# A decoder layer on eight cores: causal and band masks as products after the exponential instead of matmuls before it

## The diff under test

The two matmuls with triangles are gone. A new step `cut` stands in the order one score after its own, and multiplies the cut blocks of the exponentials by a triangle of zeros and ones: on POOL for the banded branch (`w`), on VectorE for the selected one (`s`). The value product waits for it. Three scores run ahead instead of two, and there are six tiles of exponentials. Three small buffers are shared to make room.

```diff
-    c["c_trile"] = np.where(k <= q, 0.0, NEG)
-    c["c_trigt"] = np.where(k > q, 0.0, NEG)
+    c["c_tri"] = np.concatenate([k > q, k <= q, k <= q], axis=1)
-NPT = 5
+NPT = 6
+AHEAD = 3
+CUTTER = {"w": ("pool", 0.002, 0.05), "s": ("dve", 0.00055, 0.12)}
+def triangles(stage, ci, k):
+    b = 4 * ci
+    cut = set()
+    for kt, lo, hi, col in pieces_of(stage, ci)[k]:
+        dg = kt - b
+        if dg >= 0:
+            cut.add((col + dg * 128 - lo, 1))
+        if stage == "w" and dg + 2 <= 3:
+            cut.add((col + (dg + 2) * 128 - lo, 0))
+    out = []
+    for c, what in sorted(cut):
+        if out and out[-1][0] + out[-1][2] == c and what == 1 and out[-1][2] == 128:
+            out[-1] = (out[-1][0], out[-1][1], 256)
+        else:
+            out.append((c, 128 * what, 128))
+    return out
 # attention_steps
                     out.append(("score", n, g, r, stage, k))
+                    cut()                          # the cut of the score before
+                    if stage != "c" and triangles(stage, ci, k):
+                        uncut.append(("cut", n, g, r, stage, k))
                     pend.append((n, g, r, stage, k, k == 0, k == len(ps) - 1))
-                    flush(2)
+                    flush(AHEAD)
 # planner
-            done = self.run("pe", width / 2400 + 0.055 * masks, self.get(*b), *ready)
+            done = self.run("pe", width / 2400, self.get(*b), *ready)
+        elif kind == "cut":
+            engine, per, fixed = CUTTER[st[4]]
+            took = sum(fixed + per * w for _, _, w in triangles(st[4], n % NCH_FULL, st[5]))
+            self.put(self.run(engine, took, self.get("exp", *st[1:])), "exp", *st[1:])
 # TensorE, score
-                    if stage != "c":
-                        for kt, lo, hi, col in ps:
-                            dg = kt - 4 * ci
-                            if dg >= 0:
-                                c0 = col + dg * 128 - lo
-                                mm = pe.matmul(bank[b][:, c0:c0 + 128], ident, tri[:, 0, :], start=False, stop=True)
-                            if stage == "w" and dg + 2 <= 3:
-                                c0 = col + (dg + 2) * 128 - lo
-                                mm = pe.matmul(bank[b][:, c0:c0 + 128], ident, tri[:, 1, :], start=False, stop=True)
 # VectorE (stage "s"); the same on POOL with pool.tensor_tensor and pool_cut (stage "w")
+                elif kind == "cut" and st[4] == "s":
+                    pt = PT[tok["PT", st[1:]]]
+                    dve.wait_ge(*tok["exp", st[1:]])
+                    for c0, m0, w in triangles(stage, n % NCH, k):
+                        a = dve.tensor_tensor(pt[:, c0:c0 + w], pt[:, c0:c0 + w], tri[:, m0:m0 + w], ALU.mult)
+                    a.then_inc(*up("dve_cut"))
+                    tok["exp", st[1:]] = at("dve_cut")
 # room
+        vcmpT = chot[0:64, 0:2, :]
-        rstd = sb("rstd", [128, 8 * NT], F32)
+        rstd = ss
-        hs = [sb(f"hs{i}", [128, 2, 64], F32) for i in range(2)]
+        hs = sb("hs", [128, 2, 64], F32)           # ScalarE waits until the other half was read
```

More of the change, by code:

```diff
@@ L59, in _consts @@
     q = np.arange(128)[None, :]
-    c["c_trile"] = np.where(k <= q, 0.0, NEG).astype(np.float32)
-    c["c_trigt"] = np.where(k > q, 0.0, NEG).astype(np.float32)
+    c["c_tri"] = np.concatenate([k > q, k <= q, k <= q], axis=1).astype(np.float32)
     E = np.zeros((32, S), np.float32)
@@ L124, in attention_steps, with cut @@
     pend = []
+    uncut = []
+    def cut():
+        out.extend(uncut)
+        uncut.clear()
     def flush(to):
@@ L140, in attention_steps @@
                     out.append(("score", n, g, r, stage, k))
+                    cut()
+                    if stage != "c" and triangles(stage, ci, k):
+                        uncut.append(("cut", n, g, r, stage, k))
                     pend.append((n, g, r, stage, k, k == 0, k == len(ps) - 1))
-                    flush(2)
+                    flush(AHEAD)
             if stage == "w":
+                cut()
                 flush(0)
                 out.append(("maskT", n, g))
+    cut()
     flush(0)
@@ L449, in step @@
             width = sum(hi - lo for _, lo, hi, _ in ps)
-            masks = 0
-            if stage != "c":
-                b0 = 4 * (n % NCH_FULL)
-                masks = sum((kt >= b0) + (stage == "w" and kt - b0 + 2 <= 3) for kt, _, _, _ in ps)
             b = self.bank("S")
@@ L465, in step @@
             self.put(done, "exp", *st[1:])
+        elif kind == "cut":
+            engine, per, fixed = CUTTER[st[4]]
+            ready = self.get("exp", *st[1:])
+            took = sum(fixed + per * w for _, _, w in triangles(st[4], n % NCH_FULL, st[5]))
+            self.put(self.run(engine, took, ready), "exp", *st[1:])
         elif kind == "pv":
@@ L675, in build @@
         sin = sb("sin", [128, CH], F32)
-        tri = sb("tri", [128, 2, 128], BF16)
+        tri = sb("tri", [128, 384], BF16)
         ovl = sb("ovl", [128, 4, 32], BF16)
@@ L702, in build @@
         kcmpT = sb("kcmpT", [128, 2, 128], BF16)
-        vcmpT = sb("vcmpT", [64, 2, 128], BF16)
         vcmp_aug = sb("vcmp_aug", [128, 2, 66], BF16)
@@ L741, in build @@
         rsd = [sb(f"rsd{i}", [128, 4], F32) for i in range(2)]
-        PT = [sb(f"PT{i}", [128, CH], BF16) for i in range(5)]
+        PT = [sb(f"PT{i}", [128, CH], BF16) for i in range(NPT)]
         hx = [sb(f"hx{i}", [128, 2, 64], F32) for i in range(2)]
-        hs = [sb(f"hs{i}", [128, 2, 64], F32) for i in range(2)]
+        hs = sb("hs", [128, 2, 64], F32)
         HT = [sb(f"HT{i}", [128, 2, 64], BF16) for i in range(2)]
@@ L769, in build @@
                  "act_ln", "act_proj", "act_rope", "act_cmp", "act_exp", "act_mask", "act_ret", "act_mix", "act_up",
-                 "dve_ln", "dve_rope", "dve_proj", "dve_cmp", "dve_branch", "dve_topk", "dve_ret", "dve_res",
+                 "dve_ln", "dve_rope", "dve_proj", "dve_cmp", "dve_branch", "dve_topk", "dve_ret", "dve_res", "pool_cut", "dve_cut",
                  "pool_up", "pool_ret", "pool_proj"]
@@ L1006, in pe_program @@
                                        q[:, lo:hi],
-                                       start=i == 0, stop=stage == "c", skip_group_check=True)
-                    if stage != "c":
-                        for kt, lo, hi, col in ps:
-                            dg = kt - 4 * ci
-                            if dg >= 0:
-                                c0 = col + dg * 128 - lo
-                                mm = pe.matmul(bank[b][:, c0:c0 + 128], ident, tri[:, 0, :], start=False, stop=True,
-                                               skip_group_check=True)
-                            if stage == "w" and dg + 2 <= 3:
-                                c0 = col + (dg + 2) * 128 - lo
-                                mm = pe.matmul(bank[b][:, c0:c0 + 128], ident, tri[:, 1, :], start=False, stop=True,
-                                               skip_group_check=True)
+                                       start=i == 0, stop=True, skip_group_check=True)
                     mm.then_inc(*up("pe_score"))
@@ L1302, in act_program @@
                     act.wait_ge(*tok["hx", n, kv])
-                    act.activation(hs[kv], hx[kv], AF.Exp, scale=-1.0).then_inc(*up("act_cmp"))
+                    if ("hs_read",) in tok:
+                        act.wait_ge(*tok["hs_read",])
+                    act.activation(hs, hx[kv], AF.Exp, scale=-1.0).then_inc(*up("act_cmp"))
                     tok["hs_e", n, kv] = at("act_cmp")
@@ L1307, in act_program @@
                     b, ready = tok["score", st[1:]]
-                    slot = slots % 5
+                    slot = slots % NPT
                     slots += 1
@@ L1518, in dve_program @@
                     dve.wait_ge(*tok["hs_e", n, kv])
-                    dve.tensor_scalar(hs[kv], hs[kv], 1.0, None, ALU.add).then_inc(*up("dve_cmp"))
+                    dve.tensor_scalar(hs, hs, 1.0, None, ALU.add).then_inc(*up("dve_cmp"))
                     dve.wait_ge(*at("dve_cmp"))
-                    dve.reciprocal(hs[kv], hs[kv]).then_inc(*up("dve_cmp"))
+                    dve.reciprocal(hs, hs).then_inc(*up("dve_cmp"))
                     dve.wait_ge(*at("dve_cmp"))
-                    dve.tensor_tensor(HT[kv], hx[kv], hs[kv], ALU.mult).then_inc(*up("dve_cmp"))
-                    tok["HT", n, kv] = at("dve_cmp")
+                    dve.tensor_tensor(HT[kv], hx[kv], hs, ALU.mult).then_inc(*up("dve_cmp"))
+                    tok["HT", n, kv] = tok["hs_read",] = at("dve_cmp")
                 elif kind == "cmp2":
@@ L1600, in dve_program @@
                     tok["branches", n] = tok["branch_last",] = at("dve_branch")
+                elif kind == "cut" and st[4] == "s":
+                    _, n, g, r, stage, k = st
+                    pt = PT[tok["PT", st[1:]]]
[4 more added lines that the diff above has]
+                    tok["exp", st[1:]] = at("dve_cut")
```

(10 more changed lines are left out.)

## The computation

```python
h = x + W_out(concat[NSA(heads A), Retention(heads B)])   # both read rmsnorm(x) @ W_in
y = h + W_down(relu(rmsnorm(h) @ W_up) ** 2)
# x: (16, 2048, 1024) float32; 8 query heads of 64, 2 key/value heads
# selected branch: top 8 blocks of 64 keys, a key counts if
mask = kpos <= tpos
# banded branch, window 256
wmask = (diff >= 0) & (diff < WINDOW) & (kpos >= 0)       # diff = query position - key position
p = softmax(where(mask, s, -1e30));  o = p @ v
```

## Where the time went without the edit

| | before |
|---|---|
| median of three runs | 2051.61 us |
| profiled execution | 2054.07 us |
| span of its slowest core | 2053.0 us |
| TensorE busy | 1830.7 us (89%) |
| VectorE busy | 1080.8 us (53%) |
| ScalarE busy | 1007.7 us (49%) |
| POOL busy | 448.3 us (22%) |
| chain that ended last: TensorE / VectorE / issue / DMA | 67% / 11% / 8% / 6% |
| mean granted TensorE clock, slowest core | 0.958 |

### One profiled run, no edit

One profiled execution on the slowest core, in us unless ns is written; L12 is line 12 of the kernel. 1 busy time (PEld: TensorE's weight loads), 2 busy tenths in 40 slices (PEclk: granted clock), 3 DMA queues, 4 the chain that ended last, 5 costly groups with the idle time before them and its releaser, 6 DMA issues.

```text
span 2053.0 us, 44654 instructions; the slowest of 8 cores (2030.1 to 2053.0 us)
## 1 busy us (share of the span) xinstructions
PE 1830.7 (89%) x13696; PEld 978.6 (48%) x13696; DVE 1080.8 (53%) x2585; ACT 1007.7 (49%) x2065; POOL 448.3 (22%) x423
## 2 busy tenths in 40 slices
PE   4647787999898999999989998989989998999799
PEld 2334334545554455545544455445554455555344
DVE  5457645574736356463657557464546526342322
ACT  3345434636753666546553446436564455554211
POOL 3121142223022321113111320214011230221122
PEclk9779888999999999999999999999999999999999
DMA  9977797979432544334453445324443334223442
GB/s 160 156 166 145 183 211 189 233 168 265 150 129 68 176 167 170 129 93 141 166 189 121 160 167 211 129 92 159 159 170 130 111 132 165 84 104 106 162 147 99
DMA packets 106545, 310.99 MB, mean 151 GB/s; under 512 B 15792, under 2 KB 66128, under 8 KB 81616
## 3 DMA queue, kind: packets, MB, share of 16 engines
q1 hardware_dynamic: 61440, 272.05, 38.7%
q0 software_dynamic: 44880, 36.09, 13.3%
HBM read 290.13 MB, written 43.57 MB: 163 GB/s over the span
## 4 chain that ended last, share of the span: by engine, by line
PE 67%; DVE 11%; issue 8%; DMA 6%; ACT 3%; SPq 2%; POOL 1%; DVEq 1%; ACTq 0%; POOLq 0%
PE pb L1157 19%; PE pb L1141 18%; PE pb L1005 6%; PE pb L876 5%; PE pb L1124 5%; PE pb L935 4%; PE pb L1045 4%; DMA sb_xr<-x 2%; DMA sb_WS<-w_down 2%; DMA sb_QT<-sb_turned 1%; PE pb L858 1%; SPq L1878 1%; ACT sb_PT L1316 1%; PE pb L1013 1%; DVE sb_rv L1480 1%
## 5 line engine op out<-in xcount | busy, mean ns | idle before, releaser
L1316 ACT ACTIVATE sb_PT<-pb 128x512 bf16<-128x512 f32 (+2 forms) x832 | 437.8, 577 | 280.6 <-PE pb L1045 199.7
L1157 PE MATMUL pb<-sb_WS,sb_actT 128*128 128x512 bf16 x2048 | 477.4, 381 | 8.7 <-ACT sb_xw L1291 4.1
L1141 PE MATMUL pb<-sb_T8h,sb_WS 128*128 128x512 bf16 x2048 | 471.7, 381 | 9.4 <-DVE sb_T8h L1416 4.5
L1806 POOL TENSOR_TENSOR sb_actT<-sb_relu_t 128x512 bf16<-128x512 f32 x256 | 277.2, 1086 | 604.1 <-ACT sb_relu_t L1350 603.6
L1702 DVE TENSOR_TENSOR sb_xh<-sb_xh,pb 128x512 f32<-128x512 f32 x256 | 174.5, 684 | 317.5 <-PE pb L1157 317.1
L1141 PEld LDWEIGHTS pb<-sb_T8h,sb_WS 128*128 128x128 bf16 x2048 | 195.1, 98 | 229.8 <-issue 17.2
L1157 PEld LDWEIGHTS pb<-sb_WS,sb_actT 128*128 128x128 bf16 x2048 | 193.3, 98 | 224.4 <-issue 22.2
L1350 ACT ACTIVATE sb_relu_t<-pb 128x512 f32<-128x512 f32 x256 | 152.4, 598 | 282.3 <-PE pb L1141 263.7
L1005 PE MATMUL pb<-sb_QT,sb_ksT 128*128 128x512 bf16 (+3 forms) x640 | 204.4, 352 | 17.2 <-ACT sb_QT L1325 6.3
L876 PE MATMUL pb<-sb_T8x,sb_WS 128*128 128x512 bf16 x704 | 178.1, 400 | 14.7 <-DMA sb_WS<-w_in 11.2
L1045 PEld LDWEIGHTS pb<-sb_vs_aug,sb_PT 128*128 128x128 bf16 x2176 | 128.2, 98 | 94.6 <-issue 28.0
(11 more groups left out here) (192 smaller groups left out, 2412.7 us busy)
## 6 DMA issues: line engine op xcount, KB each, us to landing
sb_WS<-wcache SPq DMA_DIRECT2D x168, 1024.0 KB, 5.9
sb_xr<-x SPq DMA_DIRECT2D x64, 512.0 KB, 4.8
wcache<-sb_WS SPq DMA_DIRECT2D x25, 1024.0 KB, 9.8
out<-sb_xh SPq DMA_DIRECT2D x32, 512.0 KB, 2.8
sb_WS<-w_in POOLq DMA_DIRECT2D x10, 1024.0 KB, 14.6
sb_WS<-w_up POOLq DMA_DIRECT2D x8, 1024.0 KB, 19.1
sb_WS<-w_down POOLq DMA_DIRECT2D x8, 1024.0 KB, 16.2
sb_QT<-sb_turned SPq DMA_DIRECT2D x128, 32.0 KB, 5.1
```

Of the source, the lines that this page charges most:

```text
L1141: mm = pe.matmul(bank[b], w[:, kc, fs * 128:(fs + 1) * 128], T8["h"][:, kc, :], start=kc == 0, stop=kc == 7, skip_group_check=True)
L1157: mm = pe.matmul(bank[b], actT[:, i, t * 128:(t + 1) * 128], w[:, i, :], start=i == 0, stop=i == 7, skip_group_check=True)
L1316: act.activation(PT[slot][:, lo:hi], bank[b][:, lo:hi], AF.Exp, scale=0.125).then_inc(*up("act_exp"))
L1806: pool.tensor_tensor(actT[:, i, :], relu_t[fs % 2], relu_t[fs % 2], ALU.mult).then_inc(*up("pool_up"))
```

## Measured

The kernel needs nearly the same time, 0.42% more.

The changed kernel takes 2060.86 us against 2052.65 us: 1.0042 times as long, 95% interval 1.0022 to 1.0063. It is slightly slower, outside the predicted range.

The account below looks back on a forecast made before the run. It took TensorE as the bound: 40 us of mask products, counted as 30 to 32 us, less 5 us for waits, plus a few for scores, new order either way; predicted 2018 us, range 1992 to 2046.

Parts of the forecast that it names:

- the cuts lie off TensorE and cost about 5 us: Multiplications on POOL and VectorE between exponential and value product: some waits would appear, 5 us taken back.
- TensorE bounds the kernel: Where the change acts, TensorE was said to be busy in about nine tenths of every slice from the tenth on.
- a freed slot shortens the run almost one for one: On TensorE, removed mask products shorten the run almost equally unless new waits replace them; 30 to 32 us counted.
- the slot sum: On TensorE, 736 removed mask products at 0.055 us each make 40 us.
- POOL's time: POOL multiplies 61,440 banded columns, about 130 us at 1086 ns for 512; a banded piece costs about 0.7 us.
- 44 us plus starts: VectorE multiplies 32,768 columns of the selected branch at 684 ns for 512, on an engine half idle.
- the new order may be worth a little either way: New order and slightly better filling of the run: as much either way as the 5 us taken back.
- The strongest way against the forecast: POOL's in-order queue delays value or down products, 0.2 us for each of 192 banded pieces: 38 us returned, about 2052 us.
- a few more off: Scores that no longer wait behind masks: a few microseconds of added gain.
- the part taken off the 40 us: About a quarter of the removed mask products belongs to the first tiles, where TensorE waits anyway; 30 to 32 us remain.

## Looking back

### Why the prediction was wrong

It forecast 2018 us, a gain of 1.7%; measured was 2060.9 us against 2052.7, a loss of 0.4%. **The main cause is the cuts: in the very same order, the kernel takes 0.9815 of the kernel before without them (2020.0 us) and 1.0042 with them, a difference of 47 us.** They use up the 27 us that the new order wins and the 11 us that the mask products had cost, and 9 us more: 27 + 11 - 47 = -9.

- **That the cuts lie off TensorE and cost about 5 us: wrong, the step that failed.** They cost 47 us, and nearly all of it can be seen on TensorE: between no cuts and both cuts, in the same order, mean busy time rose by 16 us with the same matmuls (the granted clock fell from 0.958 to 0.951) and idle time by 32 us (217.9 to 250.4).
- **That TensorE bounds the kernel and that a freed slot shortens the run almost one for one: half true, and it failed in the size.** The forecast took 30 to 32 us for 736 mask products of 0.055 us (40 us). Left out with the order kept, they were worth about 11 us in the new order and 13 us in the old. The slots themselves were sized well. In the new order mean busy time fell by 31 us (1818.3 to 1787.0), but idle time rose by 18 us (200.0 to 217.9): TensorE's mean waits for VectorE rose by 13 us and for ScalarE by 4, as it came sooner to results that were no earlier. And the granted clock fell from 0.963 to 0.958, which over some 2010 us is worth about 10 us (an estimate, span times difference), so that at one clock the busy time would have fallen by about the 40 us of the slot sum.
- **What the forecast overlooked in the cuts.** It asked only whether a value product waits for its own cut. That wait exists, 22 us on the slowest core (13.6 for POOL's, 8.5 for VectorE's). But with POOL multiplying as before into a tile that nobody reads, and VectorE's cuts left out, the kernel still took 1.2% longer than with no cuts: VectorE, with unchanged instructions, became 28 us busier (mean of the cores, 1088.4 to 1116.1), and TensorE waited 15 us more for it (138.5 to 153.8) and for nothing else; its busy time rose by 10 us at a granted clock of 0.953 instead of 0.958. With POOL's cuts read the cost was 1.6%, and VectorE's own cuts, added to them, brought 0.6%. By the ratios that is 25 us for POOL being busy, 9 us for waiting for it, 13 us for VectorE's cuts; by the mean spans 24, 14 and 11. The kernels with POOL's cuts alone ran on another chip than the one with no cuts; against the kernel before on the same chip and die, POOL being busy costs 24 and 20 us on the two dies and the waiting 11 us on both. So POOL's cuts cost clearly more than VectorE's add to them; what VectorE's would cost alone was not measured.
- **How VectorE is slowed.** Beside POOL's unread cuts VectorE's groups with two tensors in SBUF took 18 us more on one core (461.0 to 478.9) and those with an operand in PSUM none (500.6 both times). In one of the former, a product of 512 columns, the median stayed (684 and 685 ns) and the longest went from 693 to 1522 ns. Under "Who interferes with whom" the Trainium skill's page "SBUF — State Buffer" says that VectorE and GpSimd share one pair of ports to SBUF, that a VectorE instruction with two SBUF inputs contends with a GpSimd instruction that reads SBUF, and that one with at most one SBUF input, outside the two-port modes, does not. The trace agrees in these two classes. A third group, with one tensor and two scalars per partition, slowed as well (longest 631 to 1301 ns, 7 us in all); by that rule it would do so only in a two-port mode, and no run shows in which mode it ran. VectorE's own cuts, two SBUF operands, have a median of 226 ns and a longest of 1.29 us in the changed kernel.
- **POOL's time was sized too low.** 130 us were forecast from an instruction of 512 columns; 204 us were measured. The estimate of 230 ns for a start, from the two lengths of 518 and 806 ns, times 320 short instructions gives 74 us, which is the difference. A banded piece takes POOL 204.0 / 192 = 1.06 us, not 0.7. VectorE's cuts took 59 us, near the 44 us plus starts of the forecast.
- **That the new order may be worth a little either way: too small.** With the masks left on TensorE the new order with three scores ahead and six tiles takes 0.9867 of before: 27 us faster. That the result lies only 0.4% above the kernel before is owed to this gain, which the forecast had put at nothing: had the order been neutral, the change would have lost 1.8%. Which share of this comes from the look-ahead and the tiles, and which from the planner's other choices, was not separated.
- **The strongest way against the forecast** was named as POOL's queue, in which cuts and squared activations would hold each other up, with 38 us and an end at 2052 us. The size was near by luck, the mechanism was another: on one core TensorE's waits for POOL other than for cuts were 2.5 us without cuts and 2.3 with both, and ScalarE's waits for POOL's squared activations did not grow (14.2 us without cuts, 11.8 with both). What cuts behind activations may add to the waits for the cuts themselves is within the 13.6 us of those waits.
- **Two slips in the working, small beside the rest.** The terms named (31 us off, 5 back, a few more off) give a gain of about 29 us and a time of some 2022 us; the remaining 4 us to 2018 have no term. And the busy tenths of TensorE before the change show seven thin slices of 40 at the start, not nine, so the part taken off the 40 us for them should have been nearer a sixth than a quarter.

### What to carry to other kernels

A change that both moves work and lets a planner reorder the run should be taken apart by crossing the orders with the work; here gains of 27 us from the order and 11 us from the products left out hid most of a loss of 47 us in the work moved. Work put on POOL was not free in this kernel, where TensorE waits 139 us for VectorE even without the cuts: ask which of VectorE's instructions read two operands from SBUF, and count what TensorE waits for VectorE, not only the waits for the moved work. For short instructions read the price from two forms, start and columns apart, and not from one long one.

### What was not expected of the hardware

- POOL's product of bf16 tiles took 518 ns for 128 columns and 806 ns for 256 in the changed kernel: by these two, nearly half of the short one is its start. The slope is 2.25 ns a column there, 2.03 with POOL's cuts alone (525 and 785 ns), and 1.72 where a tile is multiplied by itself (500 and 720 ns). The Trainium skill's "GPSIMD Engine Reference", section 3.1, gives about 2.6 cycles of 1.2 GHz for an element of a product of two inputs, an estimate of 2.17 ns a column. The trace agrees for products of two tiles; that of a tile with itself was cheaper.
- VectorE's bf16 products of 128 and 256 columns have a median of 226 ns but a mean of 330 ns, with 1.29 us as the longest, so the mean says little of what one such instruction usually takes.
- The kernels with the most idle time on TensorE were granted the lowest mean clock: 0.963 at 200 and at 218 us of idle time with masks on TensorE, 0.951 at 250 us, 0.933 at 330 us. With the masks left out the clock was lower as well at equal idle time (0.958 at 218 us). The lower clock makes the same matmuls longer, as with the 16 us above; that the idle time is what lowers it was not tested.
